# Copying the sums to the output before the last two experts of a mixture, and adding those two experts on VectorE into gathered output rows

## Chip, cores and metric

The kernel runs on one core of one Trainium2 chip. The metric is the device time of one execution in microseconds. Three runs of the kernel before took 2032.78, 2034.25 and 2040.07 us; the median is 2034.25 us.

## What is computed

One encoder layer over 1040 tokens (16 meta tokens and 1024 inputs) of 1024 float32 features. First RMSNorm, a combined projection, differential attention with four heads beside a pooling mixer, an output projection and a residual add. Then the part that the change touches, a routed mixture of 16 experts in which every expert chooses its 130 tokens:

```python
def _expert_choice_ffn(h, w_router, w_gate, w_up, w_down):
    cap = EXPERT_CAPACITY_FACTOR * L // N_EXPERTS            # 130
    aff = softmax(h @ w_router)
    gates, idx = lax.top_k(swapaxes(aff, 1, 2), cap)
    xg = h[idx]
    a = silu(xg @ w_gate) * (xg @ w_up)
    y = (a @ w_down) * gates[..., None]
    return zeros((L, D)).at[idx].add(y)
...
h = h + _expert_choice_ffn(_rms(h, ln2_g), w_router, w_gate, w_up, w_down)
return h[:, N_META:]
```

A token may be chosen by several experts, so the rows that two experts add to can be the same rows. The meta tokens take part but are dropped from the output.

## The kernel before

Each engine has its program written out by hand, in order, and the engines meet only through semaphores. No scheduler moves anything: an instruction that waits holds up all that stands behind it on its engine.

**Attention and routing** take the first 740 us. At their end the DRAM tensor `sums` holds the residual stream, the DRAM tensor `table` the normed rows, and `idx` and `gat` the chosen rows and their gates. A row index below 16 (`META`) is a meta token.

**The expert loop** takes the rest. Weights are float32 and are multiplied in two parts: a chunk of 512 columns (2 MB) comes by DMA from SP's queue into one of four `raw` slots (line 427); ScalarE rounds a half chunk to `w_hi` (`cut_hi`, line 887); VectorE subtracts to get `w_lo` (`cut_lo`, line 1235). One half chunk is a *unit*. There are four `w_hi` and `w_lo` buffers (`CUT`), so unit n+4 is cut once TensorE has done unit n. TensorE (`products`, lines 1587 and 1590) multiplies a unit in two halves of 8 + 8 matmuls into one of three pairs of PSUM banks, and waits before it for the unit's `w_lo` and, on a first pass over a bank pair, for the sum that was taken out of that pair three groups ago (`sum_ready, g - 2`). ScalarE copies one half of the result out (`take_part`, line 896), and VectorE adds it to the other (`add_parts`, line 1242) into `gate_s`, `up_s` or `yT`.

The order of the loop on TensorE is: the 16 units of gate and up of expert e, then the 8 units of down of expert e-1. In gate and up of expert e, after units 1 and 4, it also transposes the finished `yT` of expert e-2 (`y_transposes`, line 1575: 128 rows, then the 2 that are left of 130). ScalarE scales them by the gates into `y` and `yx` (`take_y`, lines 929 and 931).

**The hidden layer** is made on GpSimd in eight steps for each expert: `hidden(e, i)` multiplies silu by up into `act_f` (line 639), again into `a_bf` (640), waits for ScalarE's rounding of `act_f` into the high half of `a_hl` (`hidden_hi`, line 910) and subtracts for the low half (642). ScalarE's `hidden_hi(e, i)` waits in its turn for `act_f`, and stands on ScalarE ahead of the next `cut_hi`:

```python
take_part(now, gate_up_group(e) + n)
if s == 3:
    hidden_hi(e, 2 * q)
ahead(now)                # cut_hi of unit now + 4
```

GpSimd also issues the indirect DMAs: `gather(e+2)` (lines 605 and 607, rows of `table` into `xg` and `xgx`) and `scatter(e-2)` (lines 616 and 618, rows of `y` and `yx` added into `sums`), both after the eighth step of expert e. A scatter waits for the one before it, since they add to the same rows.

**The end.** The last two experts' transposes, ScalarE copies and scatters come one after the other in and after the last down. When all sixteen scatters have landed, SP copies `sums` without its meta rows to the output in one 4 MB DMA (line 495) and waits for it.

Of the kernel before, what the change touches and what calls it, by code (L numbers as in the profile page):

```python
# [32 lines left out]
P = 128  # L33
# [108 lines left out]
def block_kernel(nc, x, meta_tokens, ln1_g, w_in, q_norm_g, k_norm_g, lambda_q1, lambda_k1,  # L142
# [8 lines left out]
    with ctx:  # L151
# [86 lines left out]

        x_hl = next_at("x_hl", [KD, 2 * CAP], F32R)
# [41 lines left out]
        gat = sb("gat", [P, 2, E])  # L281

# [49 lines left out]
        s_scat, s_scatx, s_out = (sem(n) for n in ("s_scat", "s_scatx", "s_out"))  # L332

# [29 lines left out]
        def _(sp):  # L363
# [129 lines left out]
            sp.wait_ge(s_scat, 16 * E)  # L493
            sp.wait_ge(s_scatx, 16 * E)
            sp.dma_start(out[0], sums[META:L, :]).then_inc(s_out, 16)
            sp.wait_ge(s_out, 16)

        @block.gpsimd
        def _(pool):
# [144 lines left out]

            gather(0)
# [12 lines left out]

        @block.scalar
        def _(act):  # L660
# [291 lines left out]
            def down(e):  # L952
                for n in range(2 * DC):
                    now = 2 * down_chunk(e) + n
                    if n % 4 >= 2:
                        take_part(now, down_group(e) + 2 * (n // 4) + n % 2)
                    ahead(now)
                    if n == 0 and e < E - 1:
                        hidden_hi(e + 1, UPS - 1)
                    if n == 1 and e < E - 2:  # L960
                        take_x(e + 2, 0)
                        take_x(e + 2, 1)
                    if n == 4 and e < E - 2:
                        take_x(e + 2, 2)
                    if n in (0, 1) and e == E - 1:
                        take_y(E - 2, n)
# [15 lines left out]
            take_y(E - 1, 0)  # L982
            take_y(E - 1, 1)

        @block.vector
        def _(dve):
# [271 lines left out]
            def sum_y(e, i):  # L1258

                if e:  # L1260
                    dve.wait_ge(y_tr, 2 * e)
                add_parts(yT[:, 2 * i:2 * i + 2, :], down_group(e) + i)
# [23 lines left out]
            def down(e):  # L1286
                for n in range(2 * DC):
                    if n % 4 >= 2:
                        sum_y(e, 2 * (n // 4) + n % 2)
                    ahead(2 * down_chunk(e) + n)  # L1290
                    if n == 1 and e < E - 2:
                        take_x(e + 2, 0)
                        take_x(e + 2, 1)
                    if n == 4 and e < E - 2:
                        take_x(e + 2, 2)

            for n in range(CUT):
                cut_lo(n)
            for b in range(3):
                take_x(0, b)  # L1300
            for e in range(E + 1):
                if e < E:
                    gate_up(e)
                if e:
                    down(e - 1)
                else:
                    for b in range(3):
                        take_x(1, b)

        @block.tensor  # L1310
        def _(pe):
# [253 lines left out]
            def y_transposes(e, rest):  # L1565

                if rest:
                    pe.wait_ge(y_taken, 2 * e + 1)
                else:
                    if e:  # L1570
                        pe.wait_ge(y_taken, 2 * e)
                    pe.wait_ge(sum_ready, down_group(e) + DC)
                for d in range(KD):
                    src = yT[:, d, P:CAP] if rest else yT[:, d, 0:P]
                    ins = pe.transpose(PS[0:CAPX if rest else P, 6 + d // 4, (d % 4) * P:(d % 4) * P + P], src, ident)  # L1575
# [25 lines left out]
            def down(e):  # L1601
                pe.wait_ge(a_pool, 3 * UPS * (e + 1))
                for n in range(2 * DC):
# [9 lines left out]
                    if n in (0, 1) and e == E - 1:  # L1613
                        y_transposes(E - 2, n)
# [35 lines left out]
```

## Time and profile before

| | |
|---|---|
| median of 3 runs | 2034.25 us (2032.78 to 2040.07) |
| the profiled execution | 2033.44 us, its span 2031.7 us |
| mean granted TensorE clock | 0.953 |
| PE busy | 1810.5 us (89%) |
| DVE busy | 1552.2 us (76%) |
| ACT busy | 1313.9 us (65%) |
| POOL busy | 840.5 us (41%) |
| chain that ended last | PE 72%, DVE 12%, ACT 6%, issue 5%, POOL 3%, DMA 2% |

The span is what lies between the first and the last instruction of the trace; the execution's own time is 1.7 us longer. Times inside the trace are counted from the span's start. PE is TensorE's matmuls, PEld its weight loads, DVE VectorE, ACT ScalarE, POOL GpSimd, SP the engine that issues most DMAs. A DMA that POOL issues shows as a busy POOL while its descriptors are written, and its data lands later; the time from issue to landing is listed apart. A bracket at the end of a row gives the engine's idle time ahead of it and the instruction that ended it. The chain that ended last runs along TensorE for most of the span, and its last pieces are ACT's `yx`, POOL's two scatters and the copy.

### The profile page before, as it was taken

The numbers are of one execution on the slowest core, as the hardware profiler recorded it, in microseconds if no ns is written. First come the engines' busy times: TensorE is split into PE (matmuls) and PEld (weight loads), VectorE is DVE, ScalarE is ACT, GpSimd is POOL, SyncE is SP. The second block draws the span as 40 slices with busy tenths as digits, with TensorE's granted clock in tenths as the row PEclk, the third lists the DMA queues.
The fourth block names the chain that finished last, engine by engine and source line by source line (L and its number), as shares of the span: only waits on it lengthen the run. The fifth ranks groups of instructions, "written<-read, shape, count | busy, mean of one in ns | idle before, by whom it ended". The sixth has DMA issues, their size and how long they took to land.

```text
span 2031.7 us, 37674 instructions
## 1 busy us (share of the span) xinstructions
PE 1810.5 (89%) x15654; PEld 1611.5 (79%) x15654; DVE 1552.2 (76%) x1558; ACT 1313.9 (65%) x1736; POOL 840.5 (41%) x578
## 2 busy tenths in 40 slices
PE   4999869999689119899999999999999999999994
PEld 3798747676545009799999999999999999999994
DVE  5139977888763876688888888888888888888882
ACT  5126666777622206677877877877877877878772
POOL 1045640000021024636556556455466465465351
PEclk9999989999889559899999999999999999999997
DMA  5012284241154226799999999999999999999994
GB/s 191 15 49 78 89 177 128 59 90 54 42 176 168 86 93 219 263 344 326 354 331 352 352 326 351 354 324 348 353 327 349 353 325 351 355 324 353 344 321 125
DMA packets 243177, 488.56 MB, mean 240 GB/s; under 512 B 9296, under 2 KB 28368, under 8 KB 242816
## 3 DMA queue, kind: packets, MB, share of 16 engines
q1 hardware_dynamic: 233920, 456.33, 63.3%
q0 software_dynamic: 9088, 29.83, 6.8%
q8 instruction: 124, 2.03, 0.4%
q14 instruction: 45, 0.37, 0.1%
HBM read 456.31 MB, written 34.01 MB: 241 GB/s over the span
## 4 chain that ended last, share of the span: by engine, by line
PE 72%; DVE 12%; ACT 6%; issue 5%; POOL 3%; DMA 2%; SPq 0%; DVEq 0%; ACTq 0%; POOLq 0%
PE PS L1587 34%; PE PS L1590 16%; PE PS L1522 3%; PE PS L1365 3%; PE PS L1350 3%; PE PS L1441 2%; PE PS L1389 2%; DVE tmp_r L1090 2%; PE PS L1421 2%; ACT w_hi L887 2%; PE PS L1404 2%; PE PS L1575 1%; PE PS L1560 1%; POOL act_f L639 1%; DMA w_out_r<-in_w_out 1%
## 5 line engine op out<-in xcount | busy, mean ns | idle before, releaser
L1235 DVE TENSOR_TENSOR w_lo<-raw,w_hi 128x2048 bf16<-128x2048 f32 x384 | 917.6, 2396 | 193.0 <-ACT w_hi L887 192.9
L887 ACT ACTIVATE w_hi<-raw 128x2048 fp32r<-128x2048 f32 x384 | 731.3, 1909 | 40.2 <-PE PS L1590 36.4
L1587 PE MATMUL PS<-x_hl,w_hi 128*128 128x260 f32 x4096 | 618.6, 293 | 4.9 <-DVE gate_s L1242 2.5
L1587 PEld LDWEIGHTS PS<-x_hl,w_hi 128*128 128x128 f32 x4096 | 523.0, 190 | 5.9 <-DVE w_lo L1235 2.9
L639 POOL TENSOR_TENSOR act_f<-silu,up_s 128x260 f32<-128x260 f32 x128 | 194.6, 1521 | 383.7 <-issue 370.4
L1590 PE MATMUL PS<-x_bf,w_lo 128*128 128x130 bf16 x4096 | 329.4, 222 | 0.0
L1587 PE MATMUL PS<-a_hl,w_hi 128*128 128x260 f32 x2048 | 308.5, 293 | 0.0
L1587 PEld LDWEIGHTS PS<-a_hl,w_hi 128*128 128x128 f32 x2048 | 261.2, 189 | 0.7 <-DVE w_lo L1235 0.2
L1590 PEld LDWEIGHTS PS<-x_bf,w_lo 128*128 128x128 bf16 x4096 | 239.3, 98 | 26.4
L642 POOL TENSOR_TENSOR a_hl<-act_f,a_hl 128x260 fp32r<-128x260 f32 x128 | 177.3, 1386 | 116.0 <-ACT a_hl L910 116.0
L896 ACT ACTIVATE low_sum<-PS 128x260 f32<-128x260 f32 x320 | 122.7, 383 | 132.5 <-PE PS L1590 131.9
L640 POOL TENSOR_TENSOR a_bf<-silu,up_s 128x260 bf16<-128x260 f32 x128 | 185.0, 1445 | 0.0
L1590 PE MATMUL PS<-a_bf,w_lo 128*128 128x130 bf16 x2048 | 164.2, 222 | 0.0
L1590 PEld LDWEIGHTS PS<-a_bf,w_lo 128*128 128x128 bf16 x2048 | 119.1, 98 | 12.0
L625 POOL TENSOR_TENSOR out_r<-out_r,hp_r 128x1024 f32<-128x1024 f32 (+1 forms) x9 | 21.5, 2388 | 212.0 <-DMA hp_r<-sums 211.9
L910 ACT ACTIVATE a_hl<-act_f 128x260 fp32r<-128x260 f32 x128 | 53.0, 414 | 84.7 <-POOL act_f L639 84.7
L1365 PE MATMUL PS<-hT_hi,w_in_hi 128*128 128x346 f32 (+1 forms) x288 | 98.8, 343 | 2.9 <-issue 2.9
L768 ACT ACTIVATE aT_hi<-PS 128x384 fp32r<-128x384 f32 (+1 forms) x108 | 49.5, 458 | 70.5 <-PE PS L1404 69.6
L605 POOL DMA_INDIRECT xg<-table,idx x16 | 45.6, 2848 | 117.2 <-DVE gat L1228 93.4
L1389 PE MATMUL PS<-stk 128*128 128x348 f32 (+1 forms) x432 | 85.8, 348 | 9.2 <-DMA stk<-parts 4.8
L1365 PE MATMUL PS<-hT_lo,w_in_hi 128*128 128x346 f32 (+1 forms) x288 | 93.2, 324 | 0.0
L1365 PE MATMUL PS<-hT_hi,w_in_lo 128*128 128x346 f32 (+1 forms) x288 | 93.0, 323 | 0.0
(160 smaller groups left out, 2508.3 us busy)
## 6 DMA issues: line engine op xcount, KB each, us to landing
raw<-in_w_gate SPq DMA_DIRECT2D x64, 2048.0 KB, 11.6
raw<-in_w_up SPq DMA_DIRECT2D x64, 2048.0 KB, 9.8
raw<-in_w_down SPq DMA_DIRECT2D x64, 2048.0 KB, 8.9
stk<-parts POOLq DMA_DIRECT2D x24, 520.0 KB, 9.5
w_raw<-in_w_in SPq DMA_DIRECT2D x12, 512.0 KB, 4.4
parts<-stage SPq DMA_DIRECT2D x16, 346.0 KB, 3.0
w_out_r<-in_w_out SPq DMA_DIRECT2D x2, 2048.0 KB, 19.8
sums<-out_half SPq DMA_DIRECT2D x16, 256.0 KB, 2.0
```

The lines of the kernel that those rows point to most:

```text
L639: pool.tensor_tensor(act_f[u][:], gate[:], up_s[u][:], ALU.mult).then_inc(a_pool, 1)
L640: pool.tensor_tensor(a_bf[e % 2][:, fs, :], gate[:], up_s[u][:], ALU.mult).then_inc(a_pool, 1)
L642: pool.tensor_tensor(a_hl[e % 2][:, fs, CAP:2 * CAP], act_f[u][:], a_hl[e % 2][:, fs, 0:CAP].bitcast(F32), ALU.subtract).then_inc(a_pool, 1)
L887: act.activation(w_hi[n % CUT][:], raw[g % RAW][:, :, 256 * u:256 * u + 256], ACT.Copy).then_inc(hi_ready, 1)
L896: act.activation(low_sum[g % 2][:], PS[:, b:b + 2, CAP:2 * CAP], ACT.Copy).then_inc(part_ready, 1)
L1235: dve.tensor_tensor(w_lo[n % CUT][:], raw[g % RAW][:, :, 256 * u:256 * u + 256], w_hi[n % CUT][:].bitcast(F32), ALU.subtract).then_inc(lo_ ...
L1350: ins = pe.matmul(PS[0:R, t % 4, :], h, w[:, k, :], start=k == 0 and n == 0, stop=k == KD - 1 and n == 2)
L1365: ins = pe.matmul(PS[:, i % 4, 0:WID[c]], w, h, start=k == 0 and n == 0, stop=k == KD - 1 and n == 2)
L1389: ins = pe.matmul(PS[0:R, 3 * m + c, 0:CHW], stk[b][:, m, n, P * q:P * q + R], stk[b][:, m, 2, CHS * c:CHS * c + CHW], start=n == 0, stop= ...
L1522: ins = pe.matmul(PS[0:R, 2 * (t % 2) + half, :], mixT[:, k, P * t:P * t + R], w_out_sb[half][:, k, :], start=k == 0, stop=k == HEADS - 1)
L1587: pe.matmul(PS[:, bank, 0:2 * CAP], hi[:, k, cols], of_hl[:, k, :], start=begins and k == 0, stop=False, skip_group_check=True)
L1590: ins = pe.matmul(PS[:, bank, 0:CAP], lo[:, k, cols], of_bf[:, k, :], start=False, stop=ends and k == KD - 1, skip_group_check=True)
```

## The change

- `scatter(e - 2)` moves on GpSimd from behind the eighth step of `hidden(e, ·)` to behind the fourth (`i == 3`). This holds for all experts that had a scatter there, e from 2 to 15.
- Experts 14 and 15 are no longer scattered into `sums`. SP copies `sums` to the output once the scatters up to expert 13 have landed (`EARLY = E - 2`), in the same place of its queue: behind all weight loads.
- For each of the last two experts in turn GpSimd gathers the expert's rows of the output into `xg` and `xgx` (`old_rows`), VectorE multiplies the transposed result by the gates and adds the gathered rows (`add_y`, one instruction for 128 rows, one for 2), and GpSimd writes the sums back over the output's rows (`new_rows`). The second expert's gather waits until the first one's rows have landed.
- VectorE works out the row numbers ahead of the loop (`find_rows`, four small instructions): the index less 16, and a number out of bounds for a meta token, which the DMA then leaves out.
- ScalarE's `take_y` for the last two experts is gone.
- On TensorE the second transposes of expert 14 move from behind unit 1 of the last down to behind unit 4, and wait for VectorE's first sum (`y_final`). The last expert's `yT` has a buffer of its own (`yT_last`, where `x_hl` was), and its second transposes go to bank 0.

```diff
+        yT_last = at("yT_last", place[0], [KD, CAP])
...
+        EARLY = E - 2
...
-            sp.wait_ge(s_scat, 16 * E)
-            sp.wait_ge(s_scatx, 16 * E)
+            sp.wait_ge(s_scat, 16 * EARLY)
+            sp.wait_ge(s_scatx, 16 * EARLY)
             sp.dma_start(out[0], sums[META:L, :]).then_inc(s_out, 16)
             sp.wait_ge(s_out, 16)
+            sp.wait_ge(s_new, 32)
+            sp.wait_ge(s_newx, 32)
...
+            def old_rows(n):
+                if n == 0:
+                    pool.wait_ge(row_set, 2)
+                    pool.wait_ge(s_out, 16)
+                    pool.wait_ge(xg_tr, 3 * E)
+                else:
+                    pool.wait_ge(s_new, 16)
+                    pool.wait_ge(s_newx, 16)
+                pool.indirect_dma_start(xg, None, out[0], bass.IndirectOffsetOnAxis(ap=row[:, 0, n:n + 1], axis=0),
+                                        bounds_check=SEQ - 1, oob_is_err=False).then_inc(s_old, 16)
...
+            def new_rows(n):
+                pool.wait_ge(y_final, 2 * n + 2)
+                pool.indirect_dma_start(out[0], bass.IndirectOffsetOnAxis(ap=row[:, 0, n:n + 1], axis=0), y_sb, None,
+                                        bounds_check=SEQ - 1, oob_is_err=False).then_inc(s_new, 16)
...
-            for e in range(E + 1):
-                if e < E:
-                    for i in range(UPS):
-                        hidden(e, i)
-                if e >= 2:
-                    scatter(e - 2)
+            for e in range(E):
+                for i in range(UPS):
+                    hidden(e, i)
+                    if i == 3 and e >= 2:
+                        scatter(e - 2)
                 if e + 2 < E:
                     gather(e + 2)
-            scatter(E - 1)
-            pool.wait_ge(s_scat, 16 * E)
-            pool.wait_ge(s_scatx, 16 * E)
+            for n in range(2):
+                old_rows(n)
+                new_rows(n)
+            pool.wait_ge(s_new, 32)
+            pool.wait_ge(s_newx, 32)
...
+                    if n == 3 and e == E - 1:
+                        add_y(0)
...
+            def add_y(n):
+                e = EARLY + n
+                if n == 0:
+                    dve.wait_ge(s_scat, 16 * EARLY)
+                    dve.wait_ge(s_scatx, 16 * EARLY)
+                else:
+                    dve.wait_ge(s_new, 16 * n)
+                    dve.wait_ge(s_newx, 16 * n)
+                dve.wait_ge(s_old, 16 * n + 16)
+                dve.wait_ge(s_oldx, 16 * n + 16)
+                dve.wait_ge(y_tr, 2 * e + 1)
+                dve.scalar_tensor_tensor(out=y_sb, in0=two_banks(6), scalar=gat[:, 0, e:e + 1], in1=xg, op0=ALU.mult,
+                                         op1=ALU.add).then_inc(y_final, 1)
+                dve.wait_ge(y_tr, 2 * e + 2)
+                dve.scalar_tensor_tensor(out=yx_sb, in0=two_banks(0 if n else 6, CAPX), scalar=gat[0:CAPX, 1, e:e + 1],
+                                         in1=xgx, op0=ALU.mult, op1=ALU.add).then_inc(y_final, 1)
...
             def y_transposes(e, rest):
-                if rest:
+                bank = 0 if rest and e == E - 1 else 6
+                if rest and e == EARLY:
+                    pe.wait_ge(y_final, 1)
+                elif rest and e < EARLY:
                     pe.wait_ge(y_taken, 2 * e + 1)
+                elif rest:
+                    pe.wait_ge(sum_ready, down_group(e) + DC)
                 else:
-                    if e:
+                    if 0 < e <= EARLY:
                         pe.wait_ge(y_taken, 2 * e)
+                    if e > EARLY:
+                        pe.wait_ge(y_final, 2)
                     pe.wait_ge(sum_ready, down_group(e) + DC)
...
-                    if n in (0, 1) and e == E - 1:
-                        y_transposes(E - 2, n)
+                    if n in (0, 4) and e == E - 1:
+                        y_transposes(E - 2, n == 4)
```

What stands in a row on the engines, before and now. First POOL, in the gate and up of the last expert, from the first instruction of the fourth hidden step on (the number at the end of a name tells buffers of one kind apart). Before:

```order
L639 TENSOR_TENSOR act_f_127<-silu_125,up_s_121 128x260
L640 TENSOR_TENSOR a_bf_115<-silu_125,up_s_121 128x260
L642 TENSOR_TENSOR a_hl_113<-act_f_127,a_hl_113 128x2x130
L639 TENSOR_TENSOR act_f_126<-silu_122,up_s_120 128x260
L640 TENSOR_TENSOR a_bf_115<-silu_122,up_s_120 128x260
L642 TENSOR_TENSOR a_hl_113<-act_f_126,a_hl_113 128x2x130
```

and now:

```order
L650 TENSOR_TENSOR act_f_128<-silu_126,up_s_122 128x260
L651 TENSOR_TENSOR a_bf_116<-silu_126,up_s_122 128x260
L653 TENSOR_TENSOR a_hl_114<-act_f_128,a_hl_114 128x2x130
L627 DMA sums<-y,idx 1040x1024
L629 DMA sums<-yx,idx 1040x1024
L650 TENSOR_TENSOR act_f_127<-silu_123,up_s_121 128x260
L651 TENSOR_TENSOR a_bf_116<-silu_123,up_s_121 128x260
L653 TENSOR_TENSOR a_hl_114<-act_f_127,a_hl_114 128x2x130
```

The two scatter DMAs now stand between the fourth and the fifth hidden step, ahead of the fifth step's `act_f`.

Second PE, in the last down, around the second transposes of expert 14 (2 rows wide). Before, behind unit 1:

```order
L1590 MATMUL PS<-a_bf_115,w_lo_107 128x130 x8
L1575 MATMUL PS<-cst,yT 2x128 [waits y_taken]
L1575 MATMUL PS<-cst,yT 2x128 x7
L1587 MATMUL PS<-a_hl_113,w_hi_104 128x260 [waits lo_ready]
L1587 MATMUL PS<-a_hl_113,w_hi_104 128x260 x7
L1590 MATMUL PS<-a_bf_115,w_lo_108 128x130 x8
```

and now, behind unit 4:

```order
L1658 MATMUL PS<-a_bf_116,w_lo_106 128x130 x8
L1643 MATMUL PS<-cst,yT 2x128 [waits y_final]
L1643 MATMUL PS<-cst,yT 2x128 x7
L1655 MATMUL PS<-a_hl_114,w_hi_103 128x260 [waits sum_ready,lo_ready]
L1655 MATMUL PS<-a_hl_114,w_hi_103 128x260 x7
L1658 MATMUL PS<-a_bf_116,w_lo_107 128x130 x8
```

These transposes have moved three units back and wait for VectorE (`y_final`) where they waited for ScalarE (`y_taken`); units 5 to 7 now stand behind that wait.

Third DVE, its last instructions. Before:

```order
L1242 TENSOR_TENSOR yT<-PS,low_sum_117 128x260
L1235 TENSOR_TENSOR w_lo_109<-raw_101,w_hi_105 128x2048
L1242 TENSOR_TENSOR yT<-PS,low_sum_116 128x260
L1242 TENSOR_TENSOR yT<-PS,low_sum_117 128x260
L151 UNCONDITIONAL_BRANCH
```

and now:

```order
L1266 TENSOR_TENSOR w_lo_109<-raw_101,w_hi_105 128x2048
L1350 SCALAR_TENSOR_TENSOR y<-PS,gat,xg 128x1024
L1353 SCALAR_TENSOR_TENSOR yx<-PS,gat,xgx 2x1024
L1273 TENSOR_TENSOR yT_last<-PS,low_sum_117 128x260
L1273 TENSOR_TENSOR yT_last<-PS,low_sum_118 128x260
L1350 SCALAR_TENSOR_TENSOR y<-PS,gat,xg 128x1024
L1353 SCALAR_TENSOR_TENSOR yx<-PS,gat,xgx 2x1024
```

VectorE has four wide instructions more, and the first two stand ahead of the last two sums of the down products.

## Rows read from the trace of the kernel before

**Rows 1.** Busy time of the engines in the expert loop, 1000 to 2000 us.
```profile
core 0: us, PE busy (x) PEld busy (x) DVE busy (x) ACT busy (x) POOL busy (x), PEclk, DMA share, GB/s
1000.00:2000.00 1000.00, 999.66 (x10444) 951.79 (x10443) 843.85 (x607) 777.58 (x873) 566.61 (x358) 1.00 0.95 337
```

**Rows 2.** Waits of ACT from 900 to 2000 us: total, times, longest.
```profile
ACT a_hl L910 <- POOL act_f L639: 66.5, 28, 2.8
```

**Rows 3.** POOL in time order, gate and up of the last expert: start, duration.
```profile
1938.57 2.80 POOL L642 TENSOR_TENSOR a_hl<-act_f,a_hl 128x260 fp32r<-128x260 f32 x1
1941.34 2.80 POOL L639 TENSOR_TENSOR act_f<-silu,up_s 128x260 f32<-128x260 f32 x1
...
1955.09 2.67 POOL L639 TENSOR_TENSOR act_f<-silu,up_s 128x260 f32<-128x260 f32 x1 [2.95 <-issue]
```

**Rows 4.** ACT in the same stretch: its roundings of the fifth and seventh steps.
```profile
1944.17 0.42 ACT L910 ACTIVATE a_hl<-act_f 128x260 fp32r<-128x260 f32 x1 [1.89 <-POOL act_f L639]
...
1957.79 0.42 ACT L910 ACTIVATE a_hl<-act_f 128x260 fp32r<-128x260 f32 x1 [2.84 <-POOL act_f L639]
```

**Rows 5.** DVE in the same stretch.
```profile
1941.13 2.40 DVE L1235 TENSOR_TENSOR w_lo<-raw,w_hi 128x2048 bf16<-128x2048 f32 x1
...
1946.43 2.62 DVE L1235 TENSOR_TENSOR w_lo<-raw,w_hi 128x2048 bf16<-128x2048 f32 x1 [2.56 <-ACT w_hi L887]
1948.97 0.42 DVE L1242 TENSOR_TENSOR gate_s<-PS,low_sum 128x260 f32<-128x260 f32 x1
...
1960.05 7.53 DVE L1235 TENSOR_TENSOR w_lo<-raw,w_hi 128x2048 bf16<-128x2048 f32 x3 [2.56 <-ACT w_hi L887]
```

**Rows 6.** TensorE: start of unit 15; weight load of unit 3 of the next down.
```profile
1950.62 1.20 PE L1587 MATMUL PS<-x_hl,w_hi 128*128 128x260 f32 x8
...
1962.73 1.02 PEld L1587 LDWEIGHTS PS<-a_hl,w_hi 128*128 128x128 f32 x8 [0.19 <-DVE w_lo L1235]
```

**Rows 7.** The scatters' two lines: duration min/median/max in ns; landing of the first.
```profile
L616 POOL DMA_INDIRECT sums<-y,idx x16: 1564/3494/3507, 965.7 to 2009.8; - x16
...
DMA to landing us min/median/max: 6.2/10.7/11.5
...
L618 POOL DMA_INDIRECT sums<-yx,idx x16: 1358/1638/1647, 969.5 to 2011.7; - x16
```

**Rows 8.** Chain that ended last, its last pieces: start, duration.
```profile
2006.85 1.05 PE PS L1575 x8
...
2007.92 1.11 ACT yx L931
...
2009.80 1.56 POOL sums L616
```

**Rows 9.** The gathers, line 605 and then line 607: from issue to landing.
```profile
DMA to landing us min/median/max: 4.8/9.2/15.5
...
DMA to landing us min/median/max: 3.6/6.7/7.1
```

**Rows 10.** SP's last weight loads (line 427), then the copy's landing (line 495).
```profile
L427 SPq DMA_DIRECT2D raw<-in_w_down x8: 367/368/368, 1928.5 to 1972.7; - x8
...
DMA to landing us min/median/max: 14.8/14.8/14.8
```

**Rows 11.** Busy time in stretches: 1982 to 1984, then around gaps on TensorE.
```profile
1982.00:1984.00 2.00, 2.00 (x23) 1.95 (x21) 1.57 (x2) 1.86 (x2) 0.00 (x0) 1.00 0.81 299
...
808.00:812.00 4.00, 2.48 (x29) 2.28 (x28) 3.48 (x3) 2.97 (x5) 1.00 (x2) 1.00 0.59 222
660.00:664.00 4.00, 1.39 (x13) 0.99 (x11) 2.46 (x4) 1.51 (x4) 0.00 (x0) 1.00 0.10 16
664.00:668.00 4.00, 2.41 (x33) 2.10 (x33) 0.62 (x2) 1.94 (x4) 0.00 (x0) 0.61 0.61 174
```

**Rows 12.** DVE: 1024 columns (line 1203) and small ones (line 1021): ns min/median/max.
```profile
L1203 DVE SCALAR_TENSOR_TENSOR out_r<-out_r,st x9: 1273/1285/1286, 583.4 to 662.7; 128x1024 f32<-128x1024 f32 x8, 16x1024 f32<-16x1024 f32 x1
...
L1021 DVE TENSOR_SCALAR st<-st x9: 138/145/155, 9.1 to 35.0; 128x1 f32<-128x1 f32 x8, 16x1 f32<-16x1 f32 x1
```

**Rows 13.** TensorE: first half unit of the loop, after a long idle time.
```profile
761.92 2.10 PE L1587 MATMUL PS<-x_hl,w_hi 128*128 128x260 f32 x8 [1.22 <-DVE x_hl L1270]
```

More of the change, by code:

```diff
@@ L281, in block_kernel, with yT_of @@
         gat = sb("gat", [P, 2, E])
+        row = sb("row", [P, 2, 2], I32)
+        meta_far = sb("meta_far", [P, 2, 2])
+        def yT_of(e):
+            return yT_last if e == E - 1 else yT
         PS = ctx.enter_context(nc.psum_tensor("PS", [P, 8, 512], F32))
@@ L332, in block_kernel @@
         s_scat, s_scatx, s_out = (sem(n) for n in ("s_scat", "s_scatx", "s_out"))
+        row_set, s_old, s_oldx, y_final, s_new, s_newx = (
+            sem(n) for n in ("row_set", "s_old", "s_oldx", "y_final", "s_new", "s_newx"))
+        EARLY = E - 2
         STEPS = HEADS * NT
@@ L643, in hidden @@
                                    a_hl[e % 2][:, fs, 0:CAP].bitcast(F32), ALU.subtract).then_inc(a_pool, 1)
+            def old_rows(n):
[8 more added lines that the diff above has]
+                                        bounds_check=SEQ - 1, oob_is_err=False).then_inc(s_old, 16)
+                pool.indirect_dma_start(xgx, None, out[0],
+                                        bass.IndirectOffsetOnAxis(ap=row[0:CAPX, 1, n:n + 1], axis=0),
+                                        bounds_check=SEQ - 1, oob_is_err=False).then_inc(s_oldx, 16)
+            def new_rows(n):
+                pool.wait_ge(y_final, 2 * n + 2)
+                pool.indirect_dma_start(out[0], bass.IndirectOffsetOnAxis(ap=row[:, 0, n:n + 1], axis=0), y_sb, None,
+                                        bounds_check=SEQ - 1, oob_is_err=False).then_inc(s_new, 16)
+                pool.indirect_dma_start(out[0], bass.IndirectOffsetOnAxis(ap=row[0:CAPX, 1, n:n + 1], axis=0), yx_sb,
+                                        None, bounds_check=SEQ - 1, oob_is_err=False).then_inc(s_newx, 16)
             gather(0)
             gather(1)
[L647 to L652 removed]
+            for e in range(E):
[3 more added lines that the diff above has]
+                        scatter(e - 2)
                 if e + 2 < E:
                     gather(e + 2)
[L655 to L657 removed]
+            for n in range(2):
[3 more added lines that the diff above has]
+            pool.wait_ge(s_newx, 32)
         @block.scalar
@@ L1295, in down, with find_rows @@
                         take_x(e + 2, 2)
+                    if n == 3 and e == E - 1:
+                        add_y(0)
+            def find_rows():
+                for r, rows in ((0, P), (1, CAPX)):
+                    two, far = idx[0:rows, r, EARLY:E], meta_far[0:rows, r, :]
+                    link(dve.tensor_scalar(far, two, float(META), float(4 * SEQ), ALU.is_lt, ALU.mult))
+                    dve.scalar_tensor_tensor(out=row[0:rows, r, :], in0=two, scalar=-float(META), in1=far, op0=ALU.add,
+                                             op1=ALU.add).then_inc(row_set, 1)
+            def add_y(n):
[14 more added lines that the diff above has]
+                                         in1=xgx, op0=ALU.mult, op1=ALU.add).then_inc(y_final, 1)
             for n in range(CUT):
@@ L1300, in _ @@
                 take_x(0, b)
+            find_rows()
             for e in range(E + 1):
@@ L1308, in _ @@
                         take_x(1, b)
+            add_y(1)
         @block.tensor
```

12 lines of the change are left out of this document (4 added, 8 removed).

## The prediction

> **What bounds the kernel now.** I began with the busy time by stretch: from 1000 to 2000 us TensorE is busy 999.66 of 1000 us at the full granted clock [rows 1]. So the expert loop costs what TensorE's products cost, and the question for any edit in it is how much free time lies between the other engines and TensorE. The waits of ScalarE say where that is little: it stands 28 times, 66.5 us in all, at `hidden_hi` for POOL's `act_f` [rows 2]. That is twice in each of 14 experts, and the last expert's two waits, 1.89 and 2.84 us [rows 4], make the same 4.7 us an expert. These waits cost nothing today only because TensorE does not notice. The trace in order of time shows how nearly it does, and the reader should follow this chain in the last expert:
>
> - POOL's fourth hidden step ends at 1938.57 + 2.80 = 1941.37, the fifth step's `act_f` at 1941.34 + 2.80 = 1944.14 [rows 3]; ScalarE rounds it at 1944.17 [rows 4].
> - Behind that rounding stands `cut_hi` of unit 15, and VectorE idled 2.56 us for it; its `cut_lo` runs from 1946.43 to 1949.05, the sum `gate_s` behind it to 1949.39 [rows 5].
> - Unit 15 needs that `w_lo`, and the PSUM pair that this sum frees. TensorE begins it at 1950.62 [rows 6]. So 1.2 us are free there.
> - The chain runs on, ScalarE and VectorE in turn, to the sum that POOL's seventh `act_f` waits for (1955.09 [rows 3]), ScalarE's second wait (1957.79 [rows 4]), `cut_hi`, and `cut_lo` at 1960.05 [rows 5], the first of three in 7.53 us, so done at about 1962.56. TensorE's weight load idled 0.19 us for it [rows 6]. Nothing is free there.
>
> Whatever delays the fifth `act_f` arrives at TensorE in full, once an expert. The end of the kernel is another stage: transposes, two ScalarE copies, two scatters [rows 8], 4 MB of copy that land 14.8 us after issue [rows 10].
>
> **The change part by part.** *The scatter's place.* Both descriptor writings now stand on POOL between the fourth step and the fifth step's `act_f`. Priced from 1941.37 on: the first scatter 3.49 us, its median [rows 7], because VectorE's `cut_lo` of 1941.13 runs on beside it to 1943.53 [rows 5]; with an idle VectorE at the kernel's end it took 1.56. The second 1.36, its shortest, since VectorE by then has nothing to do: its next `cut_lo` waits for ScalarE, which waits for this `act_f`. Three gaps of about 0.3 (between the last two scatters: 2009.80 + 1.56 to 2011.7 [rows 7, 8]), so 0.9. Then `act_f`, whose 2.80 us lay beside that `cut_lo` until 1943.53 and took 0.6 after it; the cover is gone, 0.6 remains. Sum: 1941.37 + 3.49 + 1.36 + 0.9 + 0.6 = 1947.72, which is **3.6 us** later than 1944.14. The bounds: 1.56 for the first scatter gives 1.65 us; 3.51 and 1.65, the longest of each, give 3.9. I take the median for the first scatter because it is the row in which VectorE cuts beside it, as here.
>
> At TensorE this is 3.6 - 1.2 = 2.4 us at unit 15 and the other 1.2 us at unit 3 of the next down. Fourteen experts, 2 to 15, have a scatter: 14 x 3.6 = **50.4 us** (bounds 23.1 and 54.6). What waits in the same queue behind the scatter is only this; the scatter's own conditions (its rows scaled, the scatter before landed) were met long before.
>
> A rule speaks against the price of 3.49 us. The Trainium skill, page "SBUF — State Buffer", section "Who interferes with whom", has a tensor_tensor with two inputs in SBUF hold only the shared read port and infers that descriptor writing, which needs the write port, is not held up by it. By that the first scatter would cost its 1.56 us, and the sum of this part 23.1. The trace disagrees with it so far: 3.49 us in the median beside `cut_lo`, 1.56 alone [rows 7].
>
> *Where the scatter stood before* nothing of the chain waited for it; the gather behind it still waits for TensorE's transposes of the next tokens: nothing gained. The scatter's traffic falls into the stream of weight loads as before, and no wait for a weight load shows: nothing.
>
> *The end*, on the clock of the profile before (the loop's delay shifts all of it). The copy no longer waits for the last scatters, but it stands in SP's queue behind the last weight load, issued at 1972.7 [rows 10]; that traffic ends between 1983 and 1984 (0.81 of the engines busy in that stretch [rows 11]). I let the copy's 14.8 us begin at 1983.6: 1998.4. Its bound below is 1972.7 + 14.8 = 1987.5. Then one chain, which before lay beside nothing either: POOL wakes 0.77 after its signal (2007.92 + 1.11 to 2009.80 [rows 8]); the gather lands after 4.8 [rows 9], taken at its shortest because the DMA engines are idle; VectorE's sum 1.29 [rows 12], 2005.3. TensorE has stood since the end of unit 4, about 1995, so its clock is down: eight transposes of 1.05 [rows 8] take 1.75 times that (a half unit's first part 2.10 us at the lower level [rows 13], 1.20 at the full [rows 6]), 1.8; the second sum 1.29; POOL 0.77; the write lands after 6.2 [rows 7]: 2015.4. The next gather, 0.77 + 4.8: 2020.9. Beside it TensorE does units 5 to 7: a unit is (1962.73 - 0.19 - 1950.62) / 4 = 2.98 us [rows 6], three are 8.9, one of them slow adds 2.2, then out-copy and sum 0.9 and transposes 1.05: 2007.1 + 13.1 = 2020.2, so both meet. Two sums, 2.6, POOL 0.77, the last write 6.2, half a microsecond to the end: 2031.0. Before it was 2031.7. **The end gains 0.7 us**: the copy leaves the path, and two rounds of gather and write take its place. Bounds: 10.9 us earlier by the copy's lower bound, so -11.6; landings at their medians (9.2 and 10.7 [rows 7, 9], twice each) +17.
>
> *Small things, costed at nothing:* four small VectorE instructions ahead of the loop, about 0.15 us each [rows 12], beside TensorE's first unit; 0.6 us if that cover is gone. ScalarE's four `take_y` pieces less: 2.2 us of them lay beside the last down's products, the other 2.2 stood on the path and are in the chain above. The buffer of its own for the last `yT` takes away a wait that had been met.
>
> **Sum.** 2033.44 for the profiled execution (0.8 under the median of the runs) + 50.4 - 0.7 = **2083 us**.
>
> **Rivals.**
>
> 1. *Descriptor writing is not held up by `cut_lo`* and takes its 1.56 us in the new place: the delay is 1.65 us an expert, 0.45 at unit 15 and the rest four units on. 2033.4 + 23.1 - 0.7 = 2056. Against it stands the median of 3.49; for it, that the median does not say what held those scatters. Chance 0.13. It is what the page on SBUF named above would make of this change.
> 2. *TensorE's clock falls in the gaps.* From 660 to 664 TensorE was idle for 2.6 of 4 us; in the next four the mean granted clock is 0.61, so TensorE spent part of them at the lower of its two levels, 1.2 GHz. In 808 to 812, with 1.5 idle, it stayed at 1.00 [rows 11]. The new gap of 2.4 lies between. One slow unit adds 2.2, of which 1.2 is covered by the second stall: 14 x 1.0, 2097. Two slow units: 14 x 3.3, 2129. Chance 0.10, a third of it for two.
> 3. *No slower: the lead of four units hides the issue.* It decides at unit 3 of the down: if ScalarE and VectorE catch up 3.6 us between the fifth step and there, TensorE sees nothing and only the end counts, 2033.4 - 0.7 = 2033. For it: after 1944.17 they are busy with work that is due late. Against it: each link waited for the one before in the trace, and the last one was already 0.19 us late [rows 6]. Chance 0.08.
> 4. *Faster*: the issue is hidden and the copy finishes at its lower bound: 2033.4 - 11.6 = 2022. Needs both. Chance 0.03.
>
> **How the numbers follow.** My forecast has 0.66. A measurement of this kernel can tell about 0.5% (10 us) from no change. Forecast and rivals 1 and 2 are slower by more than that (0.89), rival 3 is the same (0.08), rival 4 faster (0.03). The forecast's own range is 2060 to 2104 (end -11.6 to +17, delay a little below 3.6 to 3.9). To hold 8 in 10 the range takes in rival 1 and the one slow unit of rival 2: 2050 to 2110. Outside lie rivals 3 and 4 and the two slow units, 0.14.
>
> **What would show it.** In the profile after: both scatter lines on POOL between the fourth and fifth step, the first still about 3.5 us; ScalarE's first wait for `act_f` grown from 1.9 to about 5.5 us, 14 times; a gap of about 2.4 us on TensorE before unit 15, ended by VectorE's `gate_s`, and a shorter one three or four units on; PE's share in the loop down by some 4%. At the end a stop of about 10 us on TensorE behind unit 4 of the last down, and from the last product to the end no less than before. The prediction is wrong if TensorE stays busy through the loop (rival 3), if the first scatter takes 1.6 us there (rival 1), or if the granted clock falls in the loop (rival 2); and its last term is wrong if the copy lands well ahead of 1998 on the old clock.

## The result and the profile after

The changed kernel takes 2083.11 us (median of four runs, 2082.05 to 2089.2) beside 2035.45 us for the kernel before (four runs too, 2032.78 to 2040.07): 1.0238 times the time, 95% interval 1.021 to 1.0266. Forecast were 2083. The profiled execution has a span of 2080.2 us, 48.5 more than before, and a granted clock of 0.944.

The busy time of the engines from 1000 to 2000 us, which answers to [rows 1]:

```profile
1000.00:2000.00 1000.00, 968.62 (x9991) 919.86 (x9990) 809.62 (x585) 748.26 (x852) 528.60 (x353) 0.99 0.94 327
```

TensorE lost 31 us of 1000 (it was busy 999.66), and the mean granted clock is 0.99. Who waits for whom, from 900 to 2005 us (us in total, times, longest); of TensorE, and of ScalarE as in [rows 2]:

```profile
PE PS L1655 <- DVE gate_s L1273: 27.4, 14, 2.1
PE PS L1621 <- DVE x_hl L1301: 7.1, 7, 1.0
...
ACT a_hl L945 <- POOL act_f L650: 108.8, 27, 5.3
```

TensorE now stands 14 times for `gate_s`, 2.0 to 2.1 us in 13 experts and 0.5 in expert 8, and in seven experts for 1.0 us more; ScalarE's wait for `act_f` grew by 42.3 us. The chain behind these waits, in order of time in the last expert, is the one of [rows 3 to 6] (start, duration, engine, line; in brackets the idle time ahead):

```profile
1983.99 2.82 POOL L653 TENSOR_TENSOR a_hl<-act_f,a_hl 128x260 fp32r<-128x260 f32 x1
...
1986.54 2.41 DVE L1266 TENSOR_TENSOR w_lo<-raw,w_hi 128x2048 bf16<-128x2048 f32 x1
...
1986.96 3.48 POOL L627 DMA_INDIRECT sums<-y,idx  x1 [0.16 <-issue]
...
1990.74 1.36 POOL L629 DMA_INDIRECT sums<-yx,idx  x1 [0.30 <-issue]
...
1991.67 1.22 POOL L650 TENSOR_TENSOR act_f<-silu,up_s 128x260 f32<-128x260 f32 x1
...
1992.92 0.42 ACT L945 ACTIVATE a_hl<-act_f 128x260 fp32r<-128x260 f32 x1 [5.23 <-POOL act_f L650]
...
1995.18 2.59 DVE L1266 TENSOR_TENSOR w_lo<-raw,w_hi 128x2048 bf16<-128x2048 f32 x1 [5.89 <-ACT w_hi L922]
...
1997.69 0.42 DVE L1273 TENSOR_TENSOR gate_s<-PS,low_sum 128x260 f32<-128x260 f32 x1
...
1998.26 1.18 PE L1655 MATMUL PS<-x_hl,w_hi 128*128 128x260 f32 x8 [2.03 <-DVE gate_s L1273]
```

The fifth step's `act_f` is done at 1992.89, 6.08 us after the fourth step's end at 1986.81; before it was 2.77 (1941.37 to 1944.14). The delay is 3.31 us. TensorE's unit 15 begins at 1998.26 where it began at 1950.62: the loop costs 47.6 us up to here, and 1.1 more where the last expert's TensorE waits once for `w_lo`.

The end, by the chain of waits (start, us, what):

```profile
2011.97 31.18 issue
...
2043.99 1.08 POOL xg L665
...
2045.38 3.23 DMA xgx<-out,row
2048.84 1.29 DVE y L1350
2050.18 1.88 PE PS L1643 x8
2052.08 1.28 DVE yx L1353
...
2054.21 1.03 POOL out L674
...
2055.55 4.01 DMA out<-yx,row
...
2060.44 1.06 POOL xg L665
...
2061.81 3.10 DMA xgx<-out,row
2065.13 1.28 DVE y L1350
...
2068.44 1.02 POOL out L674
...
2069.76 0.92 POOL out L676
```

The 31.18 us end at 2043.15 with the copy's landing; SP had issued it at 2021.88. Then the two rounds follow. From issue to landing (KB each, median us) the DMAs of the end took:

```profile
xg<-out,row POOLq DMA_INDIRECT x2, 4.3
...
out<-y,row POOLq DMA_INDIRECT x2, 3.5
...
out<-sums SPq DMA_DIRECT2D x1, 21.2
```

The last row of the chain is over at 2070.7, and the span ends at 2080.2. No row of busy time fills that stretch; the rows of POOL's sequencer do (duration in ns three times, first and last start):

```profile
L151 POOLq DRAIN  x1: 7584/7584/7584, 2072.4 to 2072.4; - x1
```

So after the last write has landed, POOL's program drains for 7.58 us. In the kernel before the same row lay beside the copy, which SP issued at 2016.4:

```profile
L151 POOLq DRAIN  x1: 7255/7255/7255, 2016.6 to 2016.6; - x1
```

### The profile page after: what moved, and what is told of

It is laid out like the page before. It is cut to its first block, busy times and chain, and to the rows that moved or that the text cites. A ratio compares the mean times of both kernels' runs of the same rounds, so it can differ in the third digit from the quotient of the medians.

```text
span 2080.2 us, 37689 instructions
## 1 busy us (share of the span) xinstructions
PE 1822.9 (88%) x15654; PEld 1619.4 (78%) x15654; DVE 1557.8 (75%) x1566; ACT 1308.4 (63%) x1732; POOL 809.3 (39%) x582
## 4 chain that ended last, share of the span: by engine, by line
PE 61%; DVE 14%; issue 9%; ACT 9%; POOL 4%; DMA 2%; DVEq 0%; SPq 0%; ACTq 0%; POOLq 0%
PE PS L1655 28%; PE PS L1658 13%; ACT w_hi L922 4%; DVE w_lo L1266 3%; PE PS L1583 3%; PE PS L1426 3%; PE PS L1411 3%; PE PS L1502 2%; POOL act_f L650 2%; DVE tmp_r L1121 2%; PE PS L1450 2%; PE PS L1482 2%; PE PS L1465 2%; PE PS L1643 1%; DMA w_out_r<-in_w_out 1%
## 5 line engine op out<-in xcount | busy, mean ns | idle before, releaser
L650 POOL TENSOR_TENSOR act_f<-silu,up_s 128x260 f32<-128x260 f32 x128 | 174.0, 1359 | 388.0 <-issue 375.5
L651 POOL TENSOR_TENSOR a_bf<-silu,up_s 128x260 bf16<-128x260 f32 x128 | 193.5, 1512 | 0.0
```

The lines of the kernel that those rows point to most:

```text
L650: pool.tensor_tensor(act_f[u][:], gate[:], up_s[u][:], ALU.mult).then_inc(a_pool, 1)
L651: pool.tensor_tensor(a_bf[e % 2][:, fs, :], gate[:], up_s[u][:], ALU.mult).then_inc(a_pool, 1)
```

## The experiments

**The scatter's place.** The theory: what POOL issues between its fourth and fifth step is the whole loss. The first kernel puts the place back in the changed kernel.

```diff
-                    if i == 3 and e >= 2:
+                    if i == UPS - 1 and e >= 2:
                         scatter(e - 2)
```

> The changed kernel with one line put back: the sums of the next expert but one are again written behind the eighth step of gate/up, not behind the fourth; everything at the end (copy two experts early, gathers, additions on DVE, writing back) stays. Theory (the place of the two writings in POOL's order is the whole cost): the 14 x 3.38 us go, about 2083 - 47 = 2036 us, and TensorE waits for gate_s at unit 15 for no longer than before; the writing takes about 3.5 us as it did, beside an engine that nobody waits for. Rival (the loop's loss comes from the rest of the change, the longer end and the copy beside the last experts): 2075 to 2085 us. Against the kernel before, the theory leaves the new end by itself: within 2 us of it.

2035.69 us; 1.0004 of before (0.999 to 1.0018). As the theory says. Its waits from 900 to 1960 us hold one of TensorE, and ScalarE's are those of before:

```profile
PE PS L1621 <- DVE x_hl L1301: 0.3, 1, 0.3
...
ACT a_hl L945 <- POOL act_f L650: 66.4, 28, 2.9
```

It also measures the new end by itself: within 0.2% of nothing. The traces tell more. Executions differ mostly ahead of the first scatter: in five kernels whose program is the same up to there (before, e2, e4, e8, e10) ScalarE's first `y` starts between 916.7 and 927.1 us. From that `y` to the end of the span e1 takes 1115.4 us and the kernel before 1113.1. So the new end by itself gains nothing, and in this trace it costs 2.3 us.

The second kernel moves the place alone, in the kernel before.

```diff
     for i in range(UPS):
         hidden(e, i)
+        if i == 3 and e >= 2:
+            scatter(e - 2)
-    if e >= 2:
-        scatter(e - 2)
+    if e == E:
+        scatter(E - 2)
```

> The kernel before with only the place of the two writings moved, from behind the eighth step of gate/up to behind the fourth (14 of 16; the last two stay at the end), and the end as before. Theory (place alone): 14 x 3.38 = 47 us more, about 2083 us, TensorE stopping 2.0 us at unit 15 in each of 14 experts as in the changed kernel. Rival (the rest of the change makes the loss): 2035 us.

2083.82 us, 1.0226 of before (1.0199 to 1.0253): 48.4 us more. From ScalarE's first `y` to the end it takes 1160.1 us, and the changed kernel 1160.2, 47.1 more than before. TensorE's waits from 900 to 2010 us are those of the changed kernel:

```profile
PE PS L1589 <- DVE gate_s L1244: 27.4, 14, 2.1
PE PS L1562 <- DVE x_hl L1272: 8.0, 8, 1.0
```

The third takes the pair apart: in the changed kernel `scatter(e - 2)` keeps the issue of `y` alone, and that of the two rest rows goes back behind the eighth step.

```diff
     if i == 3 and e >= 2:
         scatter(e - 2)
+    if i == UPS - 1 and e >= 2:
+        scatter(e - 2, True)        # sums<-yx
```

> The changed kernel with the two writings taken apart: the 128 rows' one stays behind the fourth step, the rest's one goes back behind the eighth. Theory (every microsecond of issue on POOL ahead of its fifth step is passed on to TensorE): act_f of the fifth step begins about 1.2 us earlier than in the changed kernel (it began before the second issue's 1.4 us were over by 0.4), so 14 x 1.0 to 1.4 us come back: 2063 to 2069 us. Rival A (the first issue's long time beside the subtraction is all that is passed on, the second one is hidden): 2080 to 2083 us. Rival B (with the delay below what the units ahead can cover, all of it vanishes): 2036 us.

2059.58 us, 1.0105 of before (1.0078 to 1.0132): half the loss came back, 23.5 us by the medians, where I had expected 14 to 20. TensorE's waits, and POOL in the last expert:

```profile
PE PS L1625 <- DVE x_hl L1305: 13.3, 14, 1.0
PE PS L1659 <- DVE gate_s L1277: 4.8, 13, 0.4
...
1965.98 2.81 POOL L655 TENSOR_TENSOR a_hl<-act_f,a_hl 128x260 fp32r<-128x260 f32 x1
...
1968.94 3.46 POOL L631 DMA_INDIRECT sums<-y,idx  x1 [0.16 <-issue]
1971.87 1.31 POOL L652 TENSOR_TENSOR act_f<-silu,up_s 128x260 f32<-128x260 f32 x1
```

`act_f` is done 4.39 us after the fourth step's end, a delay of 1.62 in place of 3.31; 14 times the difference is 23.7. I had given the second issue less than its length because `act_f`'s row begins before the issue's row ends; it does so behind the first issue too (1971.87 against 1972.40), so the whole 1.36 + 0.30 comes off. Issue time ahead of the fifth step is passed on one for one: rivals A and B fall.

The fourth puts the pair behind the sixth step, where POOL idles for 2.94 us ahead of the next `act_f`.

```diff
-                    if i == UPS - 1 and e >= 2:
+                    if i == 5 and e >= 2:
```

> The kernel of e1_place_back with the two writings behind the sixth step of gate/up in place of the eighth. POOL waits 2.94 us there ahead of the seventh step's act_f in e1_place_back's trace, and the two issues with their gaps take 5.6 us, so act_f begins some 2.5 us later. Theory (what exceeds POOL's own idle time is passed on, at this place as at the fourth step): up to 14 x 2.5 = 35 us, 2071 us, and TensorE stops for the seventh step's cut or for the first units of down. Rival (behind the sixth step ACT and DVE are late by less than the units that TensorE still has, so that it is hidden): 2034 to 2038 us.

2032.98 us, 0.9996 of before (0.9979 to 1.0014). The rival's time, but not by its reason, and the theory's sum rested on a wrong length: the first issue takes 1.61 to 1.65 us here, in all 14 experts, not 3.5. POOL and VectorE in one expert:

```profile
1881.06 1.63 POOL L627 DMA_INDIRECT sums<-y,idx  x1 [0.17 <-issue]
...
1881.08 2.31 DVE L1266 TENSOR_TENSOR w_lo<-raw,w_hi 128x2048 bf16<-128x2048 f32 x1 [0.40 <-ACT w_hi L922]
...
1883.00 1.65 POOL L629 DMA_INDIRECT sums<-yx,idx  x1 [0.30 <-issue]
...
1884.18 2.33 POOL L650 TENSOR_TENSOR act_f<-silu,up_s 128x260 f32<-128x260 f32 x1
```

The two issues with their gaps take 3.8 us, a little more than POOL idled here, and `act_f` ends 5.6 us after the sixth step as it did: what hides them is POOL's idle time, and the units that TensorE still has are not drawn on. From ScalarE's first `y` to the end it takes 1113.2 us, 2.2 less than e1: there the copy was issued 1.9 us behind the last weight load, when the last scatter into `sums` had landed, and here 0.5 behind it. But why is the first issue short? `cut_lo` runs beside it here as well. It begins 0.02 us after the issue; in the changed kernel it had begun 0.42 ahead of it.

**What holds an issue up.** The probe adds work behind the output copy, three times each of three kinds.

```diff
+    pool.indirect_dma_start(sums, bass.IndirectOffsetOnAxis(ap=idx[:, 0, 0:1], axis=0), y_sb, None,
+                            compute_op=ALU.add).then_inc(s_pr, 16)
+    pool.indirect_dma_start(sums, bass.IndirectOffsetOnAxis(ap=idx[0:CAPX, 1, 0:1], axis=0), yx_sb, None,
+                            compute_op=ALU.add).then_inc(s_prx, 16)
...
+    times = {None: 1, "two": 6, "one": 30}[kind]
+    for i in range(times):
+        if kind == "two":
+            ins = dve.tensor_tensor(w_lo[i % 4][:], raw[0][:, :, 0:256], w_hi[0][:].bitcast(F32), ALU.subtract)
+        elif kind == "one":
+            ins = dve.tensor_tensor(yT[:, 0:2, :], PS[:, 0:2, 0:CAP], low_sum[0][:], ALU.add)
```

> The kernel before, with work put behind its output copy whose results nobody reads: nine times the pair of writings of y and yx into the sums, three each with DVE idle, with DVE in six subtractions of two SBUF inputs (the form of cut_lo), and with DVE in 30 additions of a PSUM and an SBUF input. No other transfer runs then. Theory (the subtraction of two SBUF inputs holds up the writing of descriptors on POOL): about 1.4 to 1.6 us for the first issue with DVE idle and beside the PSUM additions, and over 3 us, up to the six subtractions' 12 us, beside the subtractions. Rival A (the Trainium skill, page SBUF — State Buffer, section Who interferes with whom: such an operation holds the read port only): 1.4 to 1.6 us in all nine. Rival B (any work of DVE does it): over 3 us in six of nine. Rival C (the loads on the queues do it): 1.4 to 1.6 us in all nine.

POOL and VectorE, the first turn of each kind (the other two repeat it to 0.01 us):

```profile
2030.57 1.57 POOL L666 DMA_INDIRECT sums<-y,idx  x1 [0.56 <-POOL mark L664]
...
2037.21 13.92 DVE L1329 TENSOR_TENSOR w_lo<-raw,w_hi 128x2048 bf16<-128x2048 f32 x6 [6.89 <-POOL mark L664]
...
2037.74 3.21 POOL L666 DMA_INDIRECT sums<-y,idx  x1 [0.56 <-POOL mark L664]
2041.26 1.80 POOL L668 DMA_INDIRECT sums<-yx,idx  x1 [0.30 <-issue]
...
2051.54 13.84 DVE L1331 TENSOR_TENSOR yT<-PS,low_sum 128x260 f32<-128x260 f32 x30 [0.28 <-POOL mark L664]
...
2052.07 1.57 POOL L666 DMA_INDIRECT sums<-y,idx  x1 [0.56 <-POOL mark L664]
```

The theory holds: 1.57 us beside an idle VectorE and beside PSUM additions, 3.21 beside subtractions, and no weight load was under way. Rivals A, B and C fall. It was not the twelve microseconds of all six: at 13.92 / 6 = 2.32 us apart the first subtraction is over at about 2039.5, and the issue ends at 2040.95, 1.45 later, while the next one runs. The rows of all kernels read alike. In the changed kernel the 14 issues of `y` began 0.29 to 0.61 us into a `cut_lo` and ended 1.49 to 1.52 after that one's end; in the kernel of the sixth step they began just ahead of one, and took 1.61 to 1.65. A running subtraction holds the start of an indirect issue until it ends, and nothing after that.

That fits a read at the start, and an indirect issue reads its row numbers from SBUF. The last probe writes the same rows without them.

```diff
-    pool.indirect_dma_start(sums, bass.IndirectOffsetOnAxis(ap=idx[:, 0, 0:1], axis=0), y_sb, None,
-                            compute_op=ALU.add).then_inc(s_pr, 16)
+    pool.dma_start(sums[0:P, :], y_sb).then_inc(s_pr, 16)
```

> The kernel of e4_probe with GpSimd's nine pairs of indirect writings replaced by direct ones of the same buffers (128 rows of y, two of yx) to fixed rows of the sums: the same rows go out, no row numbers are read from SBUF. In e4_probe an indirect issue that began 0.53 us into a subtraction of two SBUF inputs ended 1.45 us after that subtraction, while the next subtraction ran, and one beside nothing or beside PSUM additions took 1.57. Theory (the reading of the row numbers from SBUF is what the subtraction holds up, the Trainium skill, page SBUF — State Buffer, section Who interferes with whom: a DVE instruction with two SBUF inputs contends with a GpSimd instruction that reads SBUF): no hold here, the same issue time in all nine, 0.6 us as the other direct writings of POOL. Rival (the making of descriptors itself is held, with or without row numbers): over 1.8 us more beside the subtractions, in three of nine.

With VectorE idle, then beside the subtractions that began at 2034.43:

```profile
2030.91 0.66 POOL L666 DMA_DIRECT2D sums<-y  x1 [0.39 <-POOL mark L664]
...
2034.75 0.56 POOL L666 DMA_DIRECT2D sums<-y  x1 [0.35 <-POOL mark L664]
```

0.56 us in eight of nine and 0.66 in the first: no hold. So it is not the making of descriptors as such. The direct form also leaves out the addition to the rows, but that is not what is held: the gathers add nothing and are held too. In the changed kernel (min/median/max in ns):

```profile
L616 POOL DMA_INDIRECT xg<-table,idx x16: 972/2660/8890, 741.0 to 1857.5; - x16
```

Two of these begin beside no subtraction and take about 1.0 us; 13 begin 0.5 to 0.9 us into one, take 2.3 to 2.7 and end 0.9 after it. The first of all, 8.9 us, fits neither and stays open. That the row numbers' read is the part held fits all the others, and is inferred from this difference, not seen by itself.

**The end.** The kernel before with no copy: the first values are stored into the output, and all scatters add into its rows.

```diff
-                sp.dma_start(sums[P * t:P * t + R, :], h2[t % 2][0:R, :]).then_inc(s_sums[t % 2], 16)
+                first = META if t == 0 else 0
+                sp.dma_start(out[0, P * t + first - META:P * t + R - META, :], h2[t % 2][first:R, :]
+                             ).then_inc(s_sums[t % 2], 16)
...
-            sp.dma_start(out[0], sums[META:L, :]).then_inc(s_out, 16)
...
-                pool.indirect_dma_start(sums, bass.IndirectOffsetOnAxis(ap=idx[:, 0, e:e + 1], axis=0), y_sb, None,
+                pool.indirect_dma_start(out[0], bass.IndirectOffsetOnAxis(ap=row[:, 0, e:e + 1], axis=0), y_sb, None,
+                                        bounds_check=SEQ - 1, oob_is_err=False,
```

> The kernel before without the copy at the end: the first values of the sums are stored straight into the output, and all 16 experts' writings add into the output's own rows (row = position less the leading rows, found by two small operations on DVE; a row that falls outside is dropped). The place of the writings is as before. Theory: the copy's landing of 14.8 us goes, but the end of POOL's program, 7.3 to 7.6 us that lay beside it, now comes after the last writing as in the changed kernel: 2035.4 - 14.8 + 7.6 = 2028 us. Rival A (that end needn't be waited for): 2021 us. Rival B (the writings into the output are slower, or wait where those into the sums did not): 2035 us or more.

2029.26 us, 0.997 of before (0.9955 to 0.9985), as the theory had it: about 6 of the copy's 14.8 us are gained (7.8 in the traces, from ScalarE's first `y` to the end: 1105.3 us against 1113.1). The drain, 7.26 us, now comes behind the last landing.

Then the same without POOL's last two waits.

```diff
-            pool.wait_ge(s_scat, 16 * E)
-            pool.wait_ge(s_scatx, 16 * E)
```

> The kernel of e5_direct with the two last waits taken from POOL (SP still waits for the same semaphores, so nothing ends before the rows have landed). Theory (the 7.6 us at POOL's end run from the moment its program ends, whatever its transfers do): they begin at the last issue, not at its landing, 2.5 to 4 us earlier: 2024 to 2026 us. Rival (what ends POOL's program waits for its transfers itself): the same as e5_direct, within 1 us.

2022.19 us, **0.9938** of before (0.9923 to 0.9953), faster than both kernels of this case. Its last two issues and its drain:

```profile
2009.33 1.57 POOL L620 DMA_INDIRECT out<-y,row  x1 [17.80 <-ACT yx L935]
2011.21 1.36 POOL L623 DMA_INDIRECT out<-yx,row  x1 [0.30 <-issue]
...
L151 POOLq DRAIN  x1: 10118/10118/10118, 2009.7 to 2009.7; - x1
```

The drain's row begins early and ends at 2019.83, 7.26 us after the last issue's end (2012.57). In the kernel with the waits it began 3.4 us after that (2015.7 against 2012.31). So it waits for the issues and not for the landings. The medians differ by 7 us, with intervals that leave about 3 to 11; the traces account for 3.4 of it (1101.9 us from ScalarE's first `y` to the end, against 1105.3), and the rest may be scatter ahead of that `y`. Against the kernel before the traces give 11.2 us less.

The same edit in the kernel with the scatters put back:

```diff
-            pool.wait_ge(s_new, 32)
-            pool.wait_ge(s_newx, 32)
```

> The kernel of e1_place_back with the two last waits taken from POOL (SP still waits for the same semaphores). Theory as for e6: the last 7.6 us begin at the last issue and not at its landing, 2 to 3 us less than e1_place_back, about 2033 to 2034 us. Rival: as e1_place_back, about 2036 us.

2034.08 us, 0.9994 of before (0.998 to 1.0008): 1.6 less than with the waits, on the theory's side, but inside the uncertainty of the two. By the medians it settles nothing. From ScalarE's first `y` to the end the trace has 1113.2 us against e1's 1115.4, 2.2 less: inside the 2 to 3 us of the theory.

What sets the drain's length? 18 more writings of two rows each behind the copy:

```diff
+            for n in range(18):
+                pool.indirect_dma_start(sums, bass.IndirectOffsetOnAxis(ap=idx[0:CAPX, 1, 0:1], axis=0), yx_sb, None,
+                                        compute_op=ALU.add).then_inc(s_more, 16)
+                pool.wait_ge(s_more, 16 * n + 16)
```

> The kernel before, with 18 more writings of two rows each put behind its output copy, one after the other, results that nobody reads. In the runs so far the last row of POOL's program (its drain, behind the last of its transfers) took 7.255 us where POOL had issued 64 transfers, 7.584 with 68 and 8.725 with 82, each half of 128 rows and half of two: 0.082 us for each. Theory (it goes by the number of transfers, whatever their size): 8.73 us here, with 82. Rival A (it goes by the rows moved): 7.26 to 7.28 us, since 36 rows are added to some 4,160. Rival B (it waits for what is under way): some other time, as nothing is under way then.

```profile
L151 POOLq DRAIN  x1: 8725/8725/8725, 2091.6 to 2091.6; - x1
```

8.725 us, the theory's number to the nanosecond of the other kernel with as many, and both rivals fall; the probe with 18 direct writings has it again. The expectation counted indirect transfers alone. With the 24 direct ones that POOL issues ahead of the experts it is 88, 92 and 106: 7.255 / 88, 7.584 / 92 and 8.725 / 106 are each 0.082 us, with next to no constant left over.

## Why the prediction came out as it did

The total, 2083, was met, and the loop's mechanism is the one forecast. Several terms and one step were not. That 2083.11 lies so near is luck besides: the forecast added 49.7 us to a profiled execution of 2033.44, and the measured difference is 47.7 over a median of 2035.45. The lower bound of the forecast's own range, 2060, does not follow from its terms either: 2033.4 + 50.4 - 11.6 is 2072, and 2060 would need a delay of 2.7 us, which is more than a little below 3.6.

- **The delay of `act_f`**: 3.6 us forecast, 3.31 in the last expert and about 3.35 in 12 others, and by the span between the first and the last `y` of ScalarE (918.6 to 1916.3 before, 920.1 to 1961.7 after, 13 periods) 3.4 an expert, with what the clock costs (below). Expert 8 is the exception that the forecast passed over: there POOL idled 2.62 us ahead of this `act_f` in the kernel before as well, the pair fills that time first, and the delay is 1.4. The first issue's 3.49 us and the second's 1.36 came out as priced (the second 1.98 once, in expert 8); `act_f`'s row began 0.4 us before the second issue's row ended, where I had let gaps and work follow one another. 14 x 3.38 is 47.3, and the first `y` was already 1.5 late, ahead of any scatter, which is within what executions differ by there. Together they are the 48.7 read above, to 0.1; the forecast's 50.4 answers to the 47.3.
- **Where TensorE stops**: 2.0 us at unit 15 (2.4 forecast). The other 1.2 were to fall on unit 3 of the next down; this was wrong. They fall on the transposes of the next tokens, which wait for `x_hl`, and in half of the experts only: 1.0 us seven times.
- **Rival 2, the clock**, had it fall in every expert or in none. It fell in 6 of 14. Two stretches behind gaps of the same 2.06 us, at 1036.8 and at 1117.2 (columns as above; the last three are granted clock, DMA share, GB/s):

```profile
1038.00:1042.00 4.00, 4.00 (x30) 3.90 (x28) 3.60 (x4) 4.00 (x5) 1.37 (x1) 0.58 1.02 366
...
1119.00:1123.00 4.00, 4.00 (x46) 3.86 (x44) 3.60 (x5) 3.61 (x5) 1.05 (x2) 1.00 1.05 404
```

  At 0.58 TensorE spent most of the stretch at 1.2 GHz, after the same idle time behind which it stayed at 2.4 the other time; what tells the two apart is open. It cost little: from 1036.8 the next gap came after 80.43 us, from 1117.2 after 80.08. The slow stretch takes the place of the second stop, 0.35 us net where I had 1.0: some 2 us in all, and they lie in the 47.3.
- **Rival 1, an issue not held up** (2056): refuted for these issues, 3.48 to 3.51 us 14 times. The sentence of the Trainium skill that stood behind it (page "SBUF — State Buffer", section "Who interferes with whom": a tensor_tensor holds only the read port, so the making of descriptors is not stalled) agrees with the direct issues, 0.56 us beside the subtractions, and not with the indirect ones. Another rule of that section bears on these: a DVE instruction with two SBUF inputs contends with a GpSimd instruction that reads SBUF. An indirect issue reads its row numbers there, and the probe agrees: 3.21 us with them, 0.56 without.
- **Rival 3, hidden**: refuted at the fourth step by TensorE's 34.5 us of waits. At the sixth the issue is hidden, but by POOL's own idle time and not by the lead of four units.
- **The end** was forecast at -0.7 us; 48.5 of span less 48.7 makes about -0.2, but for other reasons. The copy landed at 1994.4 on the old clock (2043.15 less 48.7), 4 us before my 1998.4, although it took 21.2 us from its issue in place of 14.8 [rows 10]: the last weights landed at 2031.9 and the copy 11.2 us later, less than its 14.8, so it began to move while they still came. Of the chain behind it, gather, sums and slow transposes were as priced. The last write landed after 3.8 us, not 6.2. The 6.2 is the landing of a scatter, which adds to its rows: with no weight load under way, 128 rows that are added land after 6.0 to 6.4 us (into `sums` in e4's probe as into the output in e5), and the 128 rows written over here after 3.5 and 3.4. The first round was 0.6 shorter: its writes had landed 5.4 us after the first issue's start, for 6.2. And the step that failed is "half a microsecond to the end": it was 8.0, of which 7.58 is the drain. I had read the end of before as "copy lands, kernel ends" and not looked at what lay beside the copy. 7.5 for that, less 2.4 and 0.6 for the landings and 4.0 for the copy, is 0.5: misses of both signs that happen to cancel.
- The stop of TensorE behind unit 4 of the last down was 7.76 us for the forecast 10, and PE's loss in the loop 3.1% for 4%.

## What to carry to other kernels

Before an issue is moved on an engine's queue, find the step behind it that the next engine already waits for, and look for a place on the same queue where the engine idles for about as long as the issue takes: the same pair cost 47 us behind one step and nothing two steps on. Where a POOL indirect DMA meets VectorE work on two SBUF inputs, its length is set by what runs at the moment it starts. And when a transfer is taken off the end of a program, look at what was running beside it, sequencer rows included: that is what the end will be next.

## What the runs showed of the hardware

- An indirect issue of POOL that starts into a two-input SBUF subtraction ends a fixed time after that one's end, 1.44 to 1.53 us (128 rows) or 1.23 to 1.26 us (two rows), in each of the scatters of the kernels above; otherwise a scatter's issue takes 1.56 to 1.65 and 1.33 to 1.38. Gathers of 128 rows that start in the first microsecond of one take 2.3 to 2.7 us for 1.0, the first gather of a run apart (8.9).
- A direct issue of POOL takes 0.56 us for 128 rows, with or without such a subtraction.
- With no weight load under way, 128 rows that an indirect DMA adds to DRAM rows land 6.0 to 6.4 us after the start of an issue that is not held up; in the last round of the changed kernel 128 rows that it writes over land after 3.4.
- The drain at the end of POOL's program takes 0.082 us for each DMA that POOL issued in the whole run, and runs beside landings: 7.26, 7.58 and 8.73 us for 88, 92 and 106.
